# One gather of 8 KB per U and V pair in every tile of a PEER layer

## The diff under test

All items, those of the first six tiles and the sample tokens too, gather a pair as one piece of 8 KB from `uv`. There are eight places of 8 KB (64 KB per partition, where the ring had 48 KB). Gelu and the weights go by steps of two items, the sums of a step one step behind its dots, and the step's second dot is moved behind the sums. ScalarE makes the diagonals of step q in its own step q, where it made them one step ahead, and the gelu of step q in that same step, where it ran a step later. To make room, several small buffers share memory with others, the masks are held in bf16, and the row numbers and gates of three tiles are kept instead of two chunks. No row is summed on TensorE in the steps at the end of a tile (`rate ... = 0.0`).

```diff
-RING = 12
-LAG = 12
-SHORT = 2
-PIECES = 12
-GROUP = 16
+PIECES = 8
+SHORT = 1
+GROUP = 2
...
-DOT_STEP = [a if a < QW else a + DRAIN for a in range(QU)]
-SUM_STEP = [a + DRAIN + SHORT if a >= QW else a + LAG if a + LAG < QW else QW + (a + LAG - QW) // 2 for a in range(QU)]
+DOT_STEP = list(range(QU))
+SUM_STEP = [a + SHORT for a in range(QU)]
...
+    for a in SEG_QUAD + [QU]:
+        for b in range(max(0, a - 2), min(QU, a + 1)):
+            rate[SUM_STEP[b]] = 0.0
...
 def pool_quad(pool, q):
...
-                    pool.wait_ge(slot_used[r], n)
-                pool.indirect_dma_start(out=ring[r], out_offset=None, in_=a["u"] if kind == "u" else a["v"], in_offset=place)\
-                    .then_inc(gathered[r], 16)
+                    pool.wait_ge(piece_used[r], 2 * n)
+                pool.indirect_dma_start(out=piece[r], out_offset=None, in_=a["uv"], in_offset=bass.IndirectOffsetOnAxis(ap=at, axis=0))\
+                    .then_inc(piece_here[r], 16)
...
 def act_quad(act, q):
-            for m, (at, x) in GROUP_STEP.items():
-                if at + 1 == q:
...
-            for x in [2 * at + j for at in SUMS[q + 1] for j in range(2)]:
+            for x in [2 * at + j for at in SUMS[q] for j in range(2)]:
...
+            for m, (at, x) in GROUP_STEP.items():
+                if at == q:
+                    i, k = ITEMS[x]
+                    width = k % SEG_GSIZE[i] + 1
+                    row_used(act, ("u", x))
+                    A(ag[:, m % 2, 0:width], dg[:, m % 2, 0:width], ACT.Gelu).then_inc(gelu_done, 1)
...
 def dve_quad(dve, q):
+            if q in DOTS:
+                dot(2 * DOTS[q])
             for m, (at, x) in GROUP_STEP.items():
                 i, k = ITEMS[x]
-                if at + (1 if i >= WHOLE else 2) == q:
+                if at + 1 == q:
                     dve.wait_ge(gelu_done, m + 1)
...
                 STT(y, row, wgt[:, m % 2, at:at + 1], y, ALU.mult, ALU.add).then_inc(used(("v", x))[0], 1)
+            if q in DOTS:
+                dot(2 * DOTS[q] + 1)
```

More of the change, by code:

```diff
@@ L39 @@
 N_OUT = 7
-C_ID, C_DIST, C_RESET, C_MASK = 0, 128, 384, 512
-C_IOTA = C_MASK + 8 * 128
+C_ID, C_DIST, C_RESET = 0, 128, 384
+C_IOTA = C_RESET + 1
 C_DIST_S = C_IOTA + 16
@@ L67 @@
 SEG_OF = {s: i for i, s in enumerate(SEGS)}
[L68 to L74, removed]
+STAY = SEG_OF[FIRST[NCH - 1]]
+STEPS = QU + SHORT
 QUADS = STEPS + TAIL
-DOT_STEP = [a if a < QW else a + DRAIN for a in range(QU)]
-SUM_STEP = [a + DRAIN + SHORT if a >= QW else a + LAG if a + LAG < QW else QW + (a + LAG - QW) // 2 for a in range(QU)]
+DOT_STEP = list(range(QU))
+SUM_STEP = [a + SHORT for a in range(QU)]
 DOTS = {DOT_STEP[a]: a for a in range(QU)}
@@ L82 @@
 SEG_DONE = [SUM_STEP[a + n // 2 - 1] + 1 for a, n in zip(SEG_QUAD, SEG_ITEMS)]
-SEG_GSIZE = [2 if i >= WHOLE else GROUP for i in range(len(SEGS))]
+SEG_GSIZE = [GROUP] * len(SEGS)
 SEG_GROUP = [sum((n + g - 1) // g for n, g in zip(SEG_ITEMS[:i], SEG_GSIZE)) for i in range(len(SEGS))]
 GROUP_STEP = {SEG_GROUP[i] + k // SEG_GSIZE[i]: (DOT_STEP[x // 2], x) for x, (i, k) in enumerate(ITEMS)}
-LOADS = [(i, k) for i, s in enumerate(SEGS[:WHOLE]) for k in (range(NS) if s == "S" else range(1))]
+LOADS = [(i, k) for i, s in enumerate(SEGS[:STAY]) for k in (range(NS) if s == "S" else range(1))]
 LOAD_OF = {x: n for n, x in enumerate(LOADS)}
@@ L96 @@
 STORE_AT = [q + 4 for q in SEG_DONE]
-ACC_AT = [max(SEG_SUMS[i] - 6, *([STORE_AT[i - 2]] if i >= 2 else [0])) for i in range(WHOLE)]
+ACC_AT = [max(SEG_SUMS[i] - 6, *([STORE_AT[i - 2]] if i >= 2 else [0])) for i in range(STAY)]
 def load_of(i, k):
@@ L105, in group_of @@
     return SEG_GROUP[i] + k // SEG_GSIZE[i]
[L108 to L123, removed]
 def slopes():
@@ L136, in constants @@
     c[:, C_DIST:C_DIST + 2 * P] = np.where((dist >= 0) & (dist < W), -dist, NEG)
[L137 to L142, removed]
+    c[:, C_RESET] = 1.0
     c[:, C_IOTA:C_IOTA + 16] = np.arange(16)
@@ L146, in constants, with level_masks @@
     return c
+def level_masks():
+    c, i = np.zeros((P, 8, P), np.float32), np.arange(P)
+    for l in range(LV):
+        m = (P // 2) >> l
+        s, t = i[:, None], i[None, :]
+        c[:, l] = (t // (2 * m) == s // (2 * m)) & (t % (2 * m) >= m) & (s % (2 * m) < m)
+    c[:, LV] = np.eye(P)
+    return c.reshape(P, 8 * P)
 class Signal:
@@ L380, in build @@
         scT = sb("scT", [P, 2, P])
-        E0b = sb("E0b", [P, 256])
         kdTok = sb("kdTok", [P, 2, P])
[L383 to L388, removed]
+        val = sb("val", [P, TM, HC, TOPK])
+        idx = sb("idx", [P, TM, HC, TOPK], u32)
+        eidx = sb("eidx", [P, 3, PAIRS], u32)
+        gate = sb("gate", [P, 3, PAIRS])
+        maskb = sb("maskb", [P, 8, P], bf16)
         vkS = sb("vkS", [NS, 2, KVH * HD])
@@ L391, in build @@
         wz = sb("wz", [P, KC, RANK])
-        zbT = sb("zbT", [RANK, CM])
         wg = sb("wg", [RANK, HB * DK])
@@ L414, in build @@
         qSs = sb("qSs", [P, HC, NS])
-        oS = sb("oS", [HD, P])
         gs = sb("gs", [P, PH])
-        junk = sb("junk", [P, D], bf16)
-        ringb = sb("ringb", [P, RING * D])
+        ringb = sb("ringb", [P, PIECES * 2 * D])
         n2t = sb("n2t", [P, 2, D])
@@ L433, in build @@
         dist = cst[:, C_DIST:C_DIST + 2 * P]
-        ones = cst[:, C_RESET:C_RESET + P]
-        masks = cst[:, C_MASK:C_MASK + 8 * P].rearrange("p (l t) -> p l t", l=8)
+        ones = cst[:, C_RESET:C_RESET + 1].broadcast_to((P, P))
+        masks = maskb[:, :, :]
         iota = cst[:, C_IOTA:C_IOTA + TOPK]
@@ L443, in build @@
         vaS, kSn = vkS[:, 0, :], vkS[:, 1, :]
+        gateS, eidS = vkS[:, 0, 0:PAIRS], vkS[:, 0, PAIRS:2 * PAIRS]
+        zbT = val[0:RANK, 0, :, :].rearrange("p q k -> p (q k)")
+        oS = qSs[0:HD, :, :].rearrange("p q b -> p (q b)")
+        E0b = bTb[:, HB * CM:HB * CM + 256]
+        valS = scT[0:NS, :, :].rearrange("p j t -> p (j t)").rearrange("p (q k) -> p q k", q=HC)
+        idxS = kdTok[0:NS, :, :].rearrange("p j t -> p (j t)").bitcast(u32).rearrange("p (q k) -> p q k", q=HC)
         qaT = arena[:, 0:8 * CM].rearrange("p (b t) -> p b t", b=8)
@@ L454, in recurrence_room @@
             Qd = a0[:, 8 * 256:16 * 256].rearrange("p (l t) -> p l t", l=8)
-            E0 = [a0[:, 16 * 256:17 * 256], E0b[:, :]]
+            E0 = [a0[:, 16 * 256:17 * 256], E0b]
             M1 = (ringb[:, 8 * D:9 * D] if together(c) else Pbb[:, 0:D]).rearrange("p (l t) -> p l t", l=8)
@@ L463, in build @@
         tmpS = arena[:, 2 * CM:2 * CM + 512].rearrange("p (t n) -> p t n", n=NK)
-        SsT, Ps, PsT = scT[:, 0, :], kdTok[:, 0, :], E0b[:, 0:P]
+        SsT, Ps, PsT = scT[:, 0, :], kdTok[:, 0, :], scT[:, 1, :]
         bT = bTb[:, 0:HB * CM].rearrange("p (h t) -> p h t", h=HB)
@@ L478, in build @@
         small = bTb[:, 0:1920]
[L479 to L484, removed]
+        piece = [ringb[:, r * 2 * D:(r + 1) * 2 * D] for r in range(PIECES)]
         BANKS = 6
@@ L569, in build @@
         outs = Signal(sem("outs"), ["kSn", "kwin", "state"])
-        gathered = [sem(f"gathered{r}") for r in range(RING)]
-        slot_used = [sem(f"slot_used{r}") for r in range(RING)]
         piece_here = [sem(f"piece_here{r}") for r in range(PIECES)]
@@ L581, in build @@
         v_done, y_sum, y_rms, y_out = sem("v_done"), sem("y_sum"), sem("y_rms"), sem("y_out")
+        y_square, d_msk = sem("y_square"), sem("d_msk")
         eT_done, gT_done = sem("eT_done"), sem("gT_done")
@@ L589, in unit_end, with slot_of @@
             return (kind, c, u, pair_jobs(c)[-1][0])
+        def slot_of(c, t):
+            return (FIRST[c] + t) % 3
         def tile_at(tile):
@@ L596, in used @@
         def used(x):
[L598 to L602, removed]
+            kind, n = x
             return piece_used[n % PIECES], 2 * (n // PIECES) + (1 if kind == "u" else 2)
@@ L622, in sums_of @@
             R = NS if SEGS[i] == "S" else P
-            return vog[:, tile_at(SEGS[i])[1], :] if i >= WHOLE else acc[0:R, i % 2, :]
+            return vog[:, tile_at(SEGS[i])[1], :] if i >= STAY else acc[0:R, i % 2, :]
         diagonals = [x for x, (i, k) in enumerate(ITEMS) if by_pe(x) and SEGS[i] != "S"]
@@ L629, in pool_quad @@
         def pool_quad(pool, q):
[L631 to L634, removed]
+            for x in (2 * q, 2 * q + 1):
                 i, k = ITEMS[x]
-                if kind == "u" and k == 0:
-                    if SEGS[i] == "S":
+                if SEGS[i] == "S":
+                    if k == 0:
@@ L638, in pool_quad @@
                         pool.wait_ge(eT_done, 1)
-                    else:
-                        pool.wait_ge(picked.sem, picked.at(tile_at(SEGS[i])))
-                if SEGS[i] == "S":
                     at = ixS[:, k:k + 1]
                 else:
[L644 to L658, removed]
@@ L659, in pool_quad @@
-                r, n = PLACE[(kind, x)]
+                    if k == 0:
+                        pool.wait_ge(picked.sem, picked.at(tile_at(SEGS[i])))
```

(85 more changed lines are left out.)

## The computation

```python
q = (xk @ peer_wq).reshape(blk, 8, 2, 128)            # 8 heads, 2 halves
s = einsum('thcd,hcnd->thcn', q, peer_subkeys)
val, idx = top_k(s, 16)
cand = val[:, :, 0, :, None] + val[:, :, 1, None, :]   # 16 x 16 per head
sv, si = top_k(cand, 16)
eidx = ...                                             # 8 x 16 experts of 16384
g = softmax(sv)
act = gelu(einsum('thkd,td->thk', peer_u[eidx], xk))   # U rows: dots
y = einsum('thk,thkd->td', g * act, peer_v[eidx])      # V rows: weighted sum
```

## Where the time went without the edit

| what | value |
|---|---|
| median of 3 (lowest, highest) | 3764.53 us (3760.46, 3768.36) |
| profiled execution: time, span | 3756.49 us, 3754.7 us |
| TensorE matmul busy | 2878.3 us (77%) |
| VectorE busy | 2801.9 us (75%) |
| ScalarE busy | 738.7 us (20%) |
| GpSimd busy | 2255.3 us (60%) |
| DMA moved, mean rate | 1294.61 MB, 345 GB/s |
| chain that ended last | PE 23%, DMA 23%, POOL 18%, DVE 16%, issue 15% |
| its costliest line | POOL gather into ringb, L662, 18% |

### One profiled run, no edit

How to read it: one execution, slowest core, us unless ns; L and a number is a source line. 1 busy time by engine, 2 the same in 40 slices (tenths; PEclk the granted TensorE clock), 3 DMA queues, 4 the chain that set the end, 5 groups by cost and what they waited for, 6 DMA issues and landing times.

```text
span 3754.7 us, 33134 instructions
## 1 busy us (share of the span) xinstructions
PE 2878.3 (77%) x10016; PEld 1798.7 (48%) x10016; DVE 2801.9 (75%) x5740; ACT 738.7 (20%) x1784; POOL 2255.3 (60%) x1820
## 2 busy tenths in 40 slices
PE   8888589788786989788988677978769656665555
PEld 6777566456562656453665244645556311111111
DVE  0641787887787857876879897878788876777776
ACT  1421113322111123223111101422211111111101
POOL 0000176787667755776766777778766676655553
PEclk9899799899898988899999888979889887777777
DMA  4124399999999988989999899999999898999997
GB/s 152 47 93 169 127 405 394 347 370 405 416 390 349 378 331 330 336 311 379 399 397 382 320 377 374 388 349 350 380 421 394 322 384 365 426 426 426 426 426 331
DMA packets 304256, 1294.61 MB, mean 345 GB/s; under 512 B 35288, under 2 KB 44528, under 8 KB 251184
## 3 DMA queue, kind: packets, MB, share of 16 engines
q0 software_dynamic: 260352, 1082.25, 73.9%
q1 hardware_dynamic: 43728, 210.25, 14.4%
HBM read 1276.77 MB, written 17.66 MB: 345 GB/s over the span
## 4 chain that ended last, share of the span: by engine, by line
PE 23%; DMA 23%; POOL 18%; DVE 16%; issue 15%; DVEq 2%; another core or an unknown queue 1%; ACT 1%; PEld 1%; PEldq 0%; ACTq 0%; SPq 0%; POOLq 0%
POOL ringb L662 18%; PE bank L926 9%; DMA ringb<-in_uv,eidx 7%; DMA ringb<-in_v,eidx 5%; PE vsum L836 5%; DVE ringb L1428 4%; PE bank L1123 3%; DMA arena<-in_uv,eidx 3%; DVE acc L1473 2%; DMA n2t<-in_uv,eidx 2%; DMA wring<-in_uv,eidx 2%; PE bank L966 2%; PE bank L982 1%; DVE vgb L1473 1%
## 5 line engine op out<-in xcount | busy, mean ns | idle before, releaser
L662 POOL DMA_INDIRECT ringb<-in_u,eidx x768 | 934.6, 1217 | 852.5 <-DVE eidx L1539 453.1
L836 PE MATMUL vsum<-ringb,diag 128*128 128x512 f32 x1908 | 1080.3, 710 | 425.3 <-DMA ringb<-in_v,eidx 247.9
L662 POOL DMA_INDIRECT ringb<-in_v,eidx x768 | 926.0, 1206 | 339.5 <-issue 223.0
L1428 DVE CUSTOM_DVE_ANT_0 ringb<-ringb,n2t 128x1024 f32<-128x1024 f32 x776 | 922.6, 1223 | 113.4 <-DMA ringb<-in_u,eidx 46.9
L836 PEld LDWEIGHTS vsum<-ringb,diag 128*128 128x128 f32 x1908 | 398.4, 222 | 991.2 <-issue 718.4
L926 PE MATMUL bank<-wring,nTb 128*128 128x256 f32 x3024 | 683.1, 386 | 35.4 <-DMA wring<-in_w 30.5
L926 PEld LDWEIGHTS bank<-wring,nTb 128*128 128x128 f32 x3024 | 545.3, 182 | 177.0 <-DMA wring<-in_w 36.0
L1473 DVE SCALAR_TENSOR_TENSOR acc<-ringb,wgt,acc 128x1024 f32<-128x1024 f32 x354 | 455.5, 1287 | 114.5 <-DMA ringb<-in_v,eidx 104.2
L1160 ACT ACTIVATE diag<-cst,wgt 128x128 f32<-128x128 f32 x542 | 210.7, 400 | 962.4 <-DVE wgt L1445 590.1
L966 PE MATMUL bank<-nTb,wring 128*128 128x256 f32 (+1 forms) x1152 | 264.6, 388 | 6.5 <-DMA wring<-in_w 4.0
L657 POOL DMA_INDIRECT ringb<-in_uv,eidx x126 | 181.2, 1438 | 139.6 <-DVE vgb L1473 65.5
(11 more groups left out here) (290 smaller groups left out, 3092.8 us busy)
## 6 DMA issues: line engine op xcount, KB each, us to landing
wring<-in_w SPq DMA_DIRECT2D x152, 1024.0 KB
ringb<-in_u,eidx POOLq DMA_INDIRECT x768
ringb<-in_v,eidx POOLq DMA_INDIRECT x768
n2t<-scratch_n SPq DMA_DIRECT2D x14, 512.0 KB
oab<-in_xp SPq DMA_DIRECT2D x4, 1024.0 KB, 6.9
bTb<-in_keysT SPq DMA_DIRECT2D x4, 1024.0 KB
vgb<-in_xp SPq DMA_DIRECT2D x4, 1024.0 KB, 8.9
arena<-in_s SPq DMA_DIRECT2D x8, 512.0 KB, 10.0
```

The source lines that it names most:

```text
L662: pool.indirect_dma_start(out=ring[r], out_offset=None, in_=a["u"] if kind == "u" else a["v"], in_offset=place)\
L836: last = mm(out[:, g * 512:(g + 1) * 512], lhs, row[:, g * 512:(g + 1) * 512], start=(x == first), stop=(x == end))
L1428: v.tensor_tensor_reduce(out=row, in0=row, in1=n2, scale=1.0, scalar=0.0, op0=ALU.mult, op1=ALU.add, accum_out=dg[:, m % 2, at:at + 1]).th ...
```

## Measured

Slower: a run takes 11.0% more time than it did.

The changed kernel takes 4178.2 us (median of 8, 4163.05 to 4192.27), beside 3762.51 us (median of 8, 3751.65 to 3773.12) for the kernel before: a ratio of 1.1101, 95% interval 1.1077 to 1.1124, so it is 11% slower. Its profiled execution took 4169.03 us with a span of 4167.2 us.

What follows compares the result with a forecast made beforehand. The prediction took the gather path (DMA engines, with GpSimd nearly full) to set the pace: 3764 us, less 227 us of DMA time, plus 165 us for lockstep and table loads, about 3700 us, range 3540 to 3870 us.

Steps and rivals of the forecast that it cites:

- The wait of 247.9 us for V rows: TensorE's sums: their wait for V rows, 121.9 us in 1400 us, put the gathers' gain at about 233 us.
- the lockstep of the engines: First six tiles and samples: TensorE, ScalarE and VectorE advance together, losing slack; about 165 us reaches the path.
- gelu in every step: ScalarE: roughly half of 388 steps pay two table loads of 1.283 us, adding about 500 us.
- the gathers set the pace of the first six tiles: Gather path beside the mixer: 8 KB pairs at 421 GB/s, not 377, save up to 227 us.
- The strongest way to the other side: Mixer's TensorE-VectorE exchange hangs on table load and diagonal: all 500 us land, 227 us back, about 4035 us; slower had 0.39.
- The closing tiles keep their rate: Closing tiles, already gathering 8 KB pairs: they stay at their rate of 426 GB/s.

## Review

### Why the prediction was wrong

The main cause, shown: the order of the steps, not the size of the gathers. A step has two ties from ScalarE to VectorE. The sums run one step behind the dots, so TensorE waits for ScalarE's diagonal, which waits for VectorE's weight of the same step; and ScalarE's gelu stands until the step's last dot. With that order put alone into the kernel before, with its 4 KB gathers and twelve places, the time was 4194.91 us, 1.109 times before; the whole change took 4178.2 us, 1.110 times. With both ties taken out of the changed kernel by other data (diagonals made from the gate alone, gelu of gates instead of dots) it took 3730 us, 0.987 times before.

The wait is seen in TensorE's sums over the whole stretch beside the mixer (busy us, mean ns, idle before and what ended it), before from 450 to 3100 us:

```profile
L836 PE MATMUL vsum<-ringb,diag 128*128 128x512 f32 x1656 | 889.9, 681 | 300.5 <-DMA ringb<-in_v,eidx 247.9 <-issue 17.4 <-ACT diag L1160 12.4
```

and after, from 450 to 3510 us:

```profile
L795 PE MATMUL vsum<-ringb,diag 128*128 128x512 f32 x1560 | 951.2, 757 | 622.3 <-ACT diag L1113 550.4 <-issue 66.9 <-ACT va L1139 2.0
```

The wait of 247.9 us for V rows went away, as the prediction said, but not for its reason: with the order alone changed and the gathers left at 4 KB it fell to 24.8 us as well. A wait of 550.4 us for diagonals came, where there had been 12.4 us.

The gather queue beside the mixer (packets, MB, share of 16 engines), before from 450 to 3100 us, after from 450 to 3500 us, and with both ties cut from 450 to 3060 us:

```profile
q0 software_dynamic: 224303, 819.82, 81.1%
q0 software_dynamic: 111744, 813.74, 68.1%
q0 software_dynamic: 111744, 813.74, 77.0%
```

- **That the lockstep of the engines (sums one step behind the dots instead of twelve) costs 165 us, a third of 500 us of function table loads: the step that failed.** The prediction named the lockstep, but priced it only as ScalarE's busy time. Its real price is idle time: each step is a round trip through VectorE, ScalarE and TensorE, and each engine's mixer work queues behind it. No sum of busy times holds that. The order alone cost 419 us (4194.91 beside 3775.68). Of the changed kernel's time, cutting the diagonals' tie alone gave back 263 us and the gelu's alone 57 us; both together gave 448 us.
- **That gelu in every step adds about 500 us of table loads: wrong by a factor of five.** It assumed two loads in half of the steps. Over the kernel the loads rose from 124 to 202, and 78 x 1.283 us is 100 us. ScalarE's busy time rose by 166 us (738.7 to 904.5). The kernel with both ties cut has the same 202 loads and is no slower than the kernel before, so they aren't the cause.
- **That the gathers set the pace of the first six tiles, which would gain up to 227 us of DMA time: mis-sized, and none of it reached the time.** The sum took 8 KB rows beside the mixer to move as fast as in the closing tiles (the last two, which gathered 8 KB pairs before the change too), 421 GB/s. By the rows above the gather queue moved 381 GB/s of its busy time before, 392 after and 405 with both ties cut. The busy time fell from 2149 us to 2077 us (72 us, 16 of them because 6 MB fewer fell into the window) and, with the ties cut, to 2010 us (139 us). Yet with the ties cut the 776 dots of the first six tiles and the sample tokens took 2607 us, where it was 2593 us. What sets the pace there wasn't isolated: TensorE was 78% busy, VectorE 84%, the DMA engines 92%, TensorE's sums still waited 224.8 us for diagonals, and GpSimd waited 808.1 us for TensorE's and 532.8 us for VectorE's sums to free places. The 8 KB gathers with the old lag of twelve steps were not run, so whether the gathers set the pace of the kernel before stays open.
- **The strongest way to the other side, 4035 us,** had the right chain (the exchange of TensorE and VectorE hanging on the diagonal) but the wrong price, again table loads, and set against it a gain that didn't come.
- **The closing tiles keep their rate:** right, 424 GB/s where it was 426. That their first dot comes 34 us sooner after the last one of the tiles before wasn't foreseen.

Part of the loss is TensorE itself running slower. The stretches beside the mixer, before and after (us, busy us and number of PE, PEld, DVE, ACT and POOL, TensorE clock, DMA share, GB/s):

```profile
450.00:3110.00 2660.00, 2135.33 (x7712) 1362.71 (x7712) 2137.58 (x4393) 571.02 (x1306) 1894.97 (x1564) 0.90 0.96 370
450.00:3510.00 3060.00, 2210.22 (x7591) 1385.71 (x7592) 2214.30 (x4744) 726.13 (x1697) 954.51 (x777) 0.85 0.81 318
```

Of the 400 us that the stretch grew, 325 are more idle time of TensorE and 75 more busy time, with fewer matmuls. Its granted clock fell from 0.90 to 0.85 of the 2.4 GHz level, a mean of stretches at that level and at 1.2 GHz, and a matmul of the sums took 757 ns instead of 681, while the idle time before the sums doubled from 300.5 to 622.3 us. With both ties cut that idle time was 286.4 us and the clock 0.90 again. Clock and idle time go together in these three kernels; the clock by itself wasn't tested.

The Trainium skill ("Trainium Architecture — The Big Picture", section "What this means for kernel authors") says: "A matmul on TensorE doesn't block a copy on VectorE unless you put a semaphore between them." The runs here agree for the waits between ScalarE and VectorE: with what two semaphore waits depend on taken away (and small buffers made deeper for it), 448 us came back.

### What to carry to other kernels

Before shortening a lag between producer and consumer engines, follow each wait of a step to the engine that ends it: if it ends in the same step of another engine, the step becomes a round trip, and its price is the idle time of all engines on it, not the busy time of what was added. Loosening one link can just move the wait to the next (with the sums two steps behind the dots instead of one the kernel took 4121.42 us, 57 us less, where cutting both links gave 448), so test with all links cut before paying for one. A wait for data that is seen on an engine doesn't say that faster data shortens the kernel: here such a wait fell from 247.9 to 24.8 us with the order alone changed, and the kernel took 419 us longer.

### What the runs showed of the hardware

The rate of the gather queue (bytes by its busy time) differed by stage as much as by row size. 8 KB rows made 392 GB/s beside the mixer and the weight loads in the changed kernel (813.74 MB in 68.1% of 3050 us), 405 GB/s there with both ties cut (77.0% of 2610 us), and 420 GB/s in the closing tiles (126.13 MB in 100.2% of 300 us). 4 KB rows made 381 GB/s beside the mixer in the kernel before and 366 GB/s with the order alone changed (806.24 MB in 72.3% of 3050 us). Why wasn't tested.

A function table load took 1.283 us, in all 124 of the kernel before and all 202 of the changed one, and where it was looked at nothing more. ScalarE's timeline in the kernel before:

```profile
1616.57 0.40 ACT L1160 ACTIVATE diag<-cst,wgt 128x128 f32<-128x128 f32 x1 [1.02 <-PE vsum L836]
1616.99 1.28 ACT L1151 ACT_TABLE_LOAD   x1
1618.29 0.22 ACT L1151 ACTIVATE ag<-dg 128x16 f32<-128x16 f32 x1
```

From the end of the diagonal at 1616.97 us to the start of the gelu at 1618.29 us pass 1.32 us. The Trainium skill ("ScalarE: Activation LUTs", section "What ACT_TABLE_LOAD costs") gives the load the same 1283 ns, but 2.66 us in all with a drain; the load agrees, the drain doesn't show here, and the measurement decides.
